# Third stage of a two-layer encoder: the samples' output tile moved to third place and spread over four partition quarters, scaling in halves, half of each norm's first pass on other engines

**Profiler page.** How to read it: one execution, slowest core, us unless ns; L and a number is a source line. 1 busy time by engine, 2 the same in 40 slices (tenths; PEclk the granted TensorE clock), 3 DMA queues, 4 the chain that set the end, 5 groups by cost and what they waited for, 6 DMA issues and landing times.

```text
span 1253.6 us, 20941 instructions; the slowest of 8 cores (1243.0 to 1253.6 us)
## 1 busy us (share of the span) xinstructions
PE 1135.1 (91%) x7168; PEld 624.3 (50%) x7168; DVE 600.5 (48%) x1117; ACT 447.2 (36%) x928; POOL 352.5 (28%) x343
## 2 busy tenths in 40 slices
PE   2899989899899877799999999999999999559996
PEld 1554444444444433344456666666666666424442
DVE  1321257557467645387651223223223225559997
ACT  1221145245356445133231222222222222547674
POOL 1320122122122222100000344333444337135564
PEclk9999999999899887799999999999999999879998
DMA  9895675405505400974338499765667755882234
GB/s 134 137 168 79 95 110 68 56 13 68 68 1 68 62 7 3 236 191 156 147 81 126 80 151 134 121 113 91 99 103 117 116 95 107 135 220 80 110 109 168
DMA packets 104307, 132.41 MB, mean 106 GB/s; under 512 B 6574, under 2 KB 93230, under 8 KB 99150
## 3 DMA queue, kind: packets, MB, share of 16 engines
q0 software_dynamic: 66448, 69.54, 41.3%
q1 hardware_dynamic: 37756, 61.54, 16.3%
HBM read 172.03 MB, written 29.70 MB: 161 GB/s over the span
## 4 chain that ended last, share of the span: by engine, by line
PE 75%; DVE 8%; DMA 7%; issue 5%; ACT 4%; POOL 0%; DVEq 0%; SPq 0%; ACTq 0%; POOLq 0%
PE psA L602 25%; PE pa L722 9%; PE pb L722 9%; PE pg L722 9%; PE pC L705 8%; PE pc L734 5%; PE pE L809 3%; DMA xb<-xcat 3%; DMA cs<-cst 2%; PE pS L619 2%; PE pOD L637 1%; DMA x32c<-xcat 1%; DVE x32e L1005 1%; DVE zt L1215 1%; DVE rD L1117 1%
## 5 line engine op out<-in xcount | busy, mean ns | idle before, releaser
L602 PE MATMUL psA<-W,B 128*128 128x512 bf16 x896 | 213.8, 397 | 14.4 <-ACT B L824 12.0
L602 PEld LDWEIGHTS psA<-W,B 128*128 128x128 bf16 x896 | 87.8, 101 | 126.1 <-issue 37.9
L1326 POOL TENSOR_TENSOR E<-cmask,wpolys 128x1152 bf16<-128x1152 bf16 x64 | 133.8, 2121 | 3.0 <-PE pc L734 2.7
L602 PE MATMUL psA<-B,W 128*128 128x512 bf16 (+1 forms) x768 | 131.0, 326 | 2.4 <-DVE SG L1095 2.4
L722 PE MATMUL pa<-x1T,cw 128*128 128x368 bf16 (+1 forms) x768 | 125.8, 316 | 0.3 <-issue 0.3
L722 PE MATMUL pb<-x1T,cw 128*128 128x368 bf16 (+1 forms) x768 | 125.8, 316 | 0.0
L722 PE MATMUL pg<-x1T,cw 128*128 128x368 bf16 (+1 forms) x768 | 125.5, 316 | 0.0
L1294 POOL TENSOR_TENSOR B<-og,SG 128x256 bf16<-128x256 f32 (+1 forms) x76 | 48.0, 632 | 197.7 <-DVE og L1121 163.4
L809 PE MATMUL pE<-Wk,G 128*128 128x512 bf16 x448 | 97.7, 379 | 3.0 <-DVE x32e L1005 3.0
L705 PE MATMUL pC<-W,B 128*128 128x512 bf16 x432 | 97.6, 383 | 2.5 <-POOL B L1294 2.5
L722 PEld LDWEIGHTS pb<-x1T,cw 128*128 128x128 bf16 x768 | 74.7, 97 | 42.3
(11 more groups left out here) (150 smaller groups left out, 1464.6 us busy)
## 6 DMA issues: line engine op xcount, KB each, us to landing
cw<-cwin POOLq DMA_DIRECT2D x16, 1536.0 KB, 18.2
W<-wina POOLq DMA_DIRECT2D x20, 1024.0 KB, 17.1
x32c<-xcat SPq DMA_DIRECT2D x9, 1024.0 KB, 6.0
x1s<-x32c SPq DMA_DIRECT2D x9, 1024.0 KB, 3.9
x32e<-x1s SPq DMA_DIRECT2D x8, 1024.0 KB, 5.0
y_p<-x32e SPq DMA_DIRECT2D x8, 1024.0 KB, 4.1
W<-waout POOLq DMA_DIRECT2D x3, 2048.0 KB, 18.8
xb<-xcat POOLq DMA_DIRECT2D x10, 512.0 KB, 11.1
```

The lines of the kernel that those rows point to most:

```text
L602: ins = pe.matmul(psA[c % 2][:, 0:cols], lhsT=lhsT(kk), rhs=rhs(kk), start=(kk == 0), stop=(kk == 15))
L1326: pool.tensor_tensor(out=E4[k % NE][:], in0=cmask[:].unsqueeze(1).broadcast_to([128, 36, 32]), in1=wpoly[:, k, :].unsqueeze(2).broadcast_t ...
```

**Timings so far.**

| | before |
|---|---|
| time, median of 3 (range) | 1255.83 us (1254.05 to 1256.16) |
| profiled execution: its time, span of the slowest core | 1254.64 us, 1253.6 us |
| granted TensorE clock, mean of each core | 0.960 to 0.964 |
| busy over the span: PE, VectorE, ScalarE, GpSimd | 91%, 48%, 36%, 28% |
| of 20 us from 1180 to 1200: PE, VectorE, ScalarE, GpSimd | 19.29, 18.64, 17.10, 12.92 us |

**Reference program.**

```python
def conv_tail(u_padded, g, w_dw, b_dw, ln_g, ln_b, w_out):
    c = lax.conv_general_dilated(u_padded, w_dw...)          # causal depthwise, width 31
    c = layer_norm(c + b_dw, ln_g, ln_b)                     # over 2048 channels
    return (jax.nn.silu(c) * jax.nn.silu(g)) @ w_out         # 2048 x 2048
...
xp = layer_norm(DEEPNORM_ALPHA * xp + yp, post_ln_g[i], post_ln_b[i])   # prompt, 8192 frames
xs = layer_norm(DEEPNORM_ALPHA * xs + ys, post_ln_g[i], post_ln_b[i])   # samples, 16 x 16 frames
```

**Modification.**

1. The sample tile goes from fifth to third place. Its four column groups are written to the four partition quarters of one bank, with the column group as the innermost loop, so its residual, statistics and result are 128 x 512 and no longer 32 x 2048. The statistics of the four quarters are joined by one small matmul with `gmask`. Its residual comes in, and its result goes out, in 8 transfers each; gain and bias for it come in another layout (`lnGs`, `lnBs`).
2. `scaled` works on halves of the channels (128 x 1024), tile 0 apart; the sample tile's part is two instructions on a buffer of its own, ahead of tile 0's norm.
3. For tiles 0 to 7 the subtract-and-gain pass covers only the first 1024 columns on VectorE. The other 1024 get bias and scale in one ScalarE instruction and the gain by a new GpSimd multiplication ahead of the bias.

```diff
-TILES_E = [(0, 0), (0, 1), (1, 0), (1, 1), None, (2, 0), (2, 1), (3, 0), (3, 1)]
+TILES_E = [(0, 0), (0, 1), None, (1, 0), (1, 1), (2, 0), (2, 1), (3, 0), (3, 1)]
...
+            if tile is None:
+                pe.wait_ge(h_pool, 4 * n + 4)
+                pe.wait_ge(ze_dve, 4 * n - 3)
+                for kk in range(16):
+                    for cg in range(4):
+                        ins = pe.matmul(pE[0][32 * cg:32 * cg + 32, :], lhsT=hs[:, kk, :],
+                                        rhs=Wk[kk][:, cg * 512:(cg + 1) * 512], start=(kk == 0), stop=(kk == 15))
+                ins.then_inc(ye_pe, 4)
+                continue
...
+                if n == 3 and cg == 1:
+                    pe.wait_ge(gm_dve, 1)
+                    pe.wait_ge(smp_dve, 2)
+                    pe.matmul(pR[0][:, 0:2], lhsT=gmask[:], rhs=mve[:], start=True, stop=True).then_inc(smp_pe, 1)
...
+        def finish(n):          # ScalarE
+            if TILES_E[n] is None:
+                act.wait_ge(smp_dve, 6)
+                act.activation(out=x32e[n % 3][:, 0:512], in_=x32e[n % 3][:, 0:512], func=AF.Copy,
+                               scale=rstds[:, 0:1]).then_inc(sce_act, 1)
+            else:
+                act.wait_ge(ste_dve, 4 * n + 4)
+                act.activation(out=x32e[n % 3][:, 0:1024], in_=x32e[n % 3][:, 0:1024], func=AF.Copy,
+                               scale=rstde[:, 0:1])
+                act.wait_ge(nmr_dve, full(n) + 1)
+                act.activation(out=x32e[n % 3][:, 1024:2048], in_=x32e[n % 3][:, 1024:2048], func=AF.Identity,
+                               bias=nmr[:, 0:1], scale=rstde[:, 0:1]).then_inc(sce_act, 1)
...
-        dve.scalar_tensor_tensor(out=zb[0:m, :], in0=zb[0:m, :], scalar=mv[0:m, 0:1], in1=lnG[0:m, :],
+        w = 1024 if used is not None and n < 8 else 2048
+        dve.scalar_tensor_tensor(out=zb[0:m, 0:w], in0=zb[0:m, 0:w], scalar=mv[0:m, 0:1], in1=lnG[0:m, 0:w],
                                  op0=OP.subtract, op1=OP.mult).then_inc(st_dve, 1)
...
         if used is not None and n < 8:
+            dve.wait_ge(st_dve, 4 * n + 4)
+            dve.scalar_tensor_tensor(out=nmr[:], in0=mv[:, 0:1], scalar=-1.0, in1=rstd[:], op0=OP.mult,
+                                     op1=OP.mult).then_inc(nmr_dve, 1)
             return
...
+            parts = 4 if n == 0 else 2          # scaled
+            w = 16 // parts
+            for q in range(parts):
...
+                dve.tensor_tensor(out=z[:, cs, :], in0=Cn[:, cs, s, fs], in1=r.unsqueeze(1).broadcast_to([128, w, 128]),
+                                  op=OP.mult).then_inc(zm_dve, 4 // parts)
+                dve.wait_ge(zm_dve, 4 * n + (q + 1) * (4 // parts))
+                dve.tensor_tensor(out=z[:, cs, :], in0=z[:, cs, :], in1=mr.unsqueeze(1).broadcast_to([128, w, 128]),
+                                  op=OP.subtract).then_inc(zs_dve, 4 // parts)
...
+        scaled(2)               # the sample tile, ahead of the loop
+        def sample_sums(n):
+            x = x32e[n % 3]
+            dve.wait_ge(ye_pe, 4 * n + 4)
...
+            dve.scalar_tensor_tensor(out=x[:, 0:512], in0=x[:, 0:512], scalar=ALPHA, in1=pE[0][:], op0=OP.mult,
+                                     op1=OP.add).then_inc(ze_dve, 4)
+            dve.wait_ge(ze_dve, 4 * n + 4)
+            dve.bn_stats(out=stte[:, 0, :], in_=x[:, 0:512]).then_inc(ste_dve, 4)
...
         for n, tile in enumerate(TILES_E):
+            if tile is None:
+                sample_sums(n)
+                continue
+            if n + (3 if n < 2 else 2) < 9:
+                scaled(n + (3 if n < 2 else 2))
+            if n == 3:
+                sample_norm(2)
...
+            pool.tensor_tensor(out=x32e[n % 3][:, 1024:2048], in0=x32e[n % 3][:, 1024:2048], in1=lnGe[:, 1024:2048],
+                               op=OP.mult).then_inc(gn_pool, 1)
+            pool.wait_ge(gn_pool, full(n) + 1)
+            pool.tensor_tensor(out=x32e[n % 3][:], in0=x32e[n % 3][:], in1=lnBe[:], op=OP.add).then_inc(ne_pool, 1)
```

More of the change, by code:

```diff
@@ L208, in build_nc @@
     onesb, _ = sb("onesb", [128, 64], BF)
+    oPM = top["at"]
     pmask, _ = sb("pmask", [128, 4, 128], F32)
@@ L342, in build_nc @@
     ut_sb, _ = sb("ut_sb", [64, 2048], F32, oW)
+    zsm, _ = sb("zsm", [128, 16, 4, 16], F32, oW + 8192)
     lnBe, _ = sb("lnBe", [128, 2048], F32, oW)
@@ L348, in build_nc @@
         x32e.append(t)
+    lnGs, _ = sb("lnGs", [128, 512], F32, oB1 + 32768)
+    lnBs, _ = sb("lnBs", [128, 512], F32, oPM)
+    gmask, ps_ = sb("gmask", [128, 128], F32, oB2 + 35840)
+    mvs, ps_ = sb("mvs", [128, 2], F32, ps_)
+    sds, ps_ = sb("sds", [128, 1], F32, ps_)
+    nmr, ps_ = sb("nmr", [128, 1], F32, ps_)
+    rstds, ps_ = sb("rstds", [128, 1], F32, ps_)
+    assert ps_ <= oW
     stte, p = sb("stte", [128, 4, 6], F32, p)
@@ L435, in build_nc @@
     ut_pe, ut_act = sem("ut_pe"), sem("ut_act")
+    nmr_dve, gn_pool = sem("nmr_dve"), sem("gn_pool")
+    lns_ld, gm_dve, smp_dve, smp_pe = sem("lns_ld"), sem("gm_dve"), sem("smp_dve"), sem("smp_pe")
     EV, EVAC = stage_a()
@@ L456, in phases, with full @@
         return ap[:, 0:4 * n].rearrange("p (s t) -> p s t", s=4)
+    def full(n):
+        return n if n < 2 else n - 1
     def xe_loaded(n):
-        return 16 * (n // 3 + 1) + (16 if n % 3 == 1 and n >= 4 else 0)
+        return 16 * (n // 3 + 1) + (112 if n % 3 == 2 else 0)
     def sync_engine():
@@ L537, in load_xe @@
             if TILES_E[n] is None:
-                sp.dma_start(out=x32e[n % 3][0:16, :], in_=x1s[1088:1104, :]).then_inc(xe_ld[n % 3], 16)
-                sp.dma_start(out=x32e[n % 3][16:32, :], in_=x1s[1120:1136, :]).then_inc(xe_ld[n % 3], 16)
+                for cg in range(4):
+                    for b in range(2):
+                        sp.dma_start(out=x32e[n % 3][32 * cg + 16 * b:32 * cg + 16 * b + 16, 0:512],
+                                     in_=x1s[1088 + 32 * b:1104 + 32 * b, 512 * cg:512 * cg + 512]
+                                     ).then_inc(xe_ld[n % 3], 16)
             else:
@@ L550, in store_y @@
             if TILES_E[n] is None:
-                sp.dma_start(out=y_s[0], in_=x32e[n % 3][0:16, :]).then_inc(y_st[n % 3], 16)
-                sp.dma_start(out=y_s[1], in_=x32e[n % 3][16:32, :]).then_inc(y_st[n % 3], 16)
+                for cg in range(4):
+                    for b in range(2):
+                        sp.dma_start(out=y_s[b, :, 512 * cg:512 * cg + 512],
+                                     in_=x32e[n % 3][32 * cg + 16 * b:32 * cg + 16 * b + 16, 0:512]
+                                     ).then_inc(y_st[n % 3], 16)
             else:
@@ L573, in sync_engine @@
         sp.dma_start(out=lnBe[:], in_=plbd[1]).then_inc(lnb_ld, 16)
+        sp.wait_ge(mr_dve, 4)
+        for cg in range(4):
+            for dst, src in ((lnGs, plgd), (lnBs, plbd)):
+                sp.dma_start(out=dst[32 * cg:32 * cg + 32, :], in_=src[1, 0:32, 512 * cg:512 * cg + 512]
+                             ).then_inc(lns_ld, 16)
         for n in range(9):
@@ L952, in swish @@
         def swish(n):
+            if TILES_E[n] is None:
+                act.wait_ge(zs_dve, 4 * n + 4)
+                for ct in range(16):
+                    ins = act.activation(out=zsm[:, ct, :, :], in_=zsm[:, ct, :, :], func=AF.Silu,
+                                         bias=clb[:, ct:ct + 1], scale=clg[:, ct:ct + 1])
+                ins.then_inc(sw_act, 4)
+                return
+            z = zt[full(n) % 2]
             for q in range(4):
-                act.wait_ge(zs_dve, 4 * n + (4 if TILES_E[n] is None else q + 1))
-                w = 64 if TILES_E[n] is None else 128
+                act.wait_ge(zs_dve, 4 * n + (q + 1 if n == 0 else 2 * (q // 2) + 2))
                 for ct in range(4 * q, 4 * q + 4):
-                    ins = act.activation(out=zt[n % 2][:, ct, 0:w], in_=zt[n % 2][:, ct, 0:w], func=AF.Silu,
+                    ins = act.activation(out=z[:, ct, :], in_=z[:, ct, :], func=AF.Silu,
                                          bias=clb[:, ct:ct + 1], scale=clg[:, ct:ct + 1])
@@ L961, in y_deviation @@
         def y_deviation(n):
[L962 to L965, removed]
+            if TILES_E[n] is None:
+                act.wait_ge(smp_dve, 4)
+                act.activation(out=sds[:], in_=mvs[:, 1:2], func=AF.Sqrt, bias=epst[:], scale=-1.0).then_inc(sde_act, 1)
+            else:
+                act.wait_ge(ste_dve, 4 * n + 2)
+                act.activation(out=sde[:], in_=mve[:, 1:2], func=AF.Sqrt, bias=epst[:], scale=1.0).then_inc(sde_act, 1)
         act.activation(out=warm[:], in_=epst[:], func=AF.Ln)
@@ L983, in scalar_engine @@
         act.activation(out=rs[:], in_=m2s[:], func=AF.Exp, scale=-0.5).then_inc(rs_act, 1)
+        def finish(n):
+            if TILES_E[n] is None:
+                act.wait_ge(smp_dve, 6)
+                act.activation(out=x32e[n % 3][:, 0:512], in_=x32e[n % 3][:, 0:512], func=AF.Copy,
```

(109 more changed lines are left out.)

**Effect.** The edit hardly moved the run time (+0.18%).

The changed kernel takes 1256.72 us (median of 18 runs) against 1254.92 us for the kernel before (median of 18): the ratio is 1.0018, with a 95% interval of 1.0011 to 1.0025. It is slower by about 2.3 us, where a gain of 6.5 us was forecast. Ratios here leave out disturbed runs, which take up to 200 us longer; medians hold all runs.

A forecast was written before the change was run, and what follows sets the result against it. The prediction took TensorE and VectorE, both nearly full in the last 130 us, as the bound. It summed -10.5 + 2.5 + 3 - 1.5 to about -6.5 us, giving 1249.5 us, range 1245 to 1256.5 us.

The forecast's parts named there:

- The sample tile on four quarters: Sample tile on TensorE: 64 matmuls over four column quarters side by side, 13.97 us to about 3.5, gain up to 10.5.
- VectorE's lighter tile: VectorE per tile: scaling about 0.6 us less, half a gain pass about 1.1 less; 14 us falls to about 12.4.
- The late start: Before tile 0's norm: the sample's scaling and the mask now stand there, so tile 1 starts about 2.5 us later.
- The wait behind the sample tile: Behind the shortened sample tile: TensorE waits about 3 us for VectorE to finish tile 1.
- the extra hold: VectorE slipping in between GpSimd's two instructions: held 1 to 2 us more a tile, hidden by TensorE's lead.
- The tail: Behind TensorE's last matmul: the time to the kernel's end was to keep its length.
- The strongest way to the other side: Gain pass waits 4 to 5 us in most tiles, TensorE up to 8 behind sample tile: 1258 us; slower overall 0.12.
- the four waits of the kernel before that are gone: Gaps between the later tiles on TensorE: closing them was to save 1.5 us.

**Why the prediction was wrong.**

The main cause: VectorE's new one-column product of mean and reciprocal deviation (it serves the half of each norm that the change gave to ScalarE and GpSimd) has both operands in SBUF, and it stood still while GpSimd added a bias, 4.20 us right in front of the instruction that lets TensorE go on behind the sample tile and 4.22 us in front of the last tile. With nothing but its second operand moved to PSUM the product took 0.15 us each time and the kernel 1251.31 us, a ratio of 0.9959 (0.9942 to 0.9977) to the kernel before, against 1.0018 for the change as made: a difference of 0.59%, or 7.4 us. The whole miss, from a forecast gain of 6.5 us to a loss of 2.3, is 8.8 us.

- **The sample tile on four quarters** of the partitions was to save up to 10.5 us on TensorE. Right: 3.64 us in place of 13.97. The Trainium skill says in "TensorEngine Tiling (Array Packing)", section Key Properties, that different tiles of the array can load weights and multiply in parallel; this trace agrees, with those 3.64 us. But in the change as made the gain bought almost no time. With the same 64 matmuls ordered one quarter after the other the tile took 11.45 us, 7.8 us more, yet TensorE ended only 1.2 us later, and the kernel's ratio was 1.0020 (1.0006 to 1.0035), not to be told from 1.0018. With the quarters in turn VectorE, not TensorE, decided when the next tile could start: it freed the bank 5.6 us after the sample tile's last matmul (1149.94 to 1155.57).
- **VectorE's lighter tile** (scaling in halves, half a gain pass) was to take 12.4 us in place of 14. Nearly right: 13.1 us from one tile's statistics to the next's where nothing was held (1135.19 to 1148.31), and 1.215 us for each half of the scaling.
- **The late start** of tile 1, by the sample's scaling and the mask that now stand in front, was forecast as 2.5 us. Right: it was 2.6. Tile 1 began 9.6 us after the samples' mean product on VectorE, 7.0 before. Not in the sum was what followed TensorE's 8.01 us of waiting there (0.82 before, where tile 0 ended 4.6 us later against that product): the granted clock fell to 0.50, and tile 1 took 15.97 us, 2.0 more.
- **The wait behind the sample tile**, for VectorE to finish tile 1, was forecast as 3 us. It was 5.89 (5.48 to 6.51 over the eight cores), and the step that failed is the sentence that, if VectorE slips in between GpSimd's multiplication and addition, "the extra hold is 1 to 2 us a tile, which TensorE's lead hides". VectorE did slip in with its gain pass (1.91 us). The forecast looked at that pass alone and gave the product, which comes next, no duration. It met nearly the whole addition: 4.20 us. Over the seven tiles the two were held 2.8 us a tile on average (16.5 and 13.4 us in all, where seven of the shortest would be 9.0 and 1.1). Nor had TensorE any lead there: it had run out of work with the short sample tile, and the forecast itself had it waiting there. In the later tiles the lead did hide the holds, a gain pass of 5.07 us among them: on the slowest core TensorE went through the last 352 matmuls without a wait. Behind the 5.89 us the clock fell to 0.50 again, and the first half of the next tile took 9.99 us; with that wait filled by matmuls of no use it took 7.07, and the kernel's ratio fell to 0.9996 (0.9986 to 1.0006).
- **The tail** "keeps its length": wrong. From TensorE's last matmul to the end it was 13.8 us, 11.0 before. The held product made VectorE late for the last tile, by 0.6 us at its statistics, and delayed ScalarE's second half of tile 7, so that GpSimd's addition for tile 7 ran into the last gain pass: 4.60 us in place of 2.35. With the product's operand in PSUM the tail was 11.0 or 11.1 us on five cores; on three it was 12.1, for there GpSimd's addition still met the last gain pass (3.45 us on the slowest core).
- **The strongest way to the other side** was that the gain pass waits for GpSimd's whole multiplication and addition, 4 to 5 us in most tiles. It named the right engine and the right hold, but the wrong instruction: of seven halved gain passes one took 5.07 us and the others 1.28 to 3.18. That its time, 1258 us, came nearer than the forecast is luck in part.

The sum, as measured on the slowest cores: -10.3 for the sample tile, +2.6 for the start, +2.0 and +2.9 for the lower clock behind the two waits, +5.9 for the new wait, -3.55 for the four waits of the kernel before that are gone (0.44, 0.19, 1.41, 1.51; forecast as 1.5) make -0.5 us at TensorE's end; with +2.8 in the tail that is +2.3 us, which is what the ratio shows. The kernel with the product's operand in PSUM, 5.1 us faster than the kernel before by its ratio, comes near the forecast gain of 6.5; in part that is luck too, for the 2.0 us of lower clock at tile 1, which the forecast left out, and the 2.05 us that the closed waits gave beyond their forecast cancel.

The hold itself was to be read in the profile before: the gain pass took 2.35 us alone and 6.57 us across an addition. What had to be asked is which other instructions share its kind of operands. The Trainium skill states it in "SBUF — State Buffer", section Who interferes with whom: a VectorE instruction with two SBUF inputs contends with a GpSimd instruction that reads SBUF, and the ports that the two share are an exclusive lock. This trace agrees, for an instruction of one column: it took 4.20 us, and ended 0.01 us after the addition; the residual's addition and the scaling, with an operand in PSUM, ran at their usual 0.67 and 1.22 us beside GpSimd's work.

With the split of the norm undone as a whole the kernel took 1253.89 us, a ratio of 0.9985 (0.9970 to 0.9999): the held gain pass of tile 1 (4.19 us) then left a wait of 3.89 us. The split is worth having, but only with a product that does not wait.

Open: how much of the start's 2.6 us and of tile 1's 2.0 us is paid in the end, for no run took them away.

**What to carry to other kernels.**

Before moving work to GpSimd, list every VectorE instruction with two SBUF operands that can fall beside it, the one-column ones too: its duration can be its own plus what is left of GpSimd's instruction (4.22 us for 0.16 here). If one of them stands in front of a bank's release, give it an operand in PSUM or put it behind. And a matmul stage made shorter pays only as far as the engine that frees its next bank is ahead; otherwise it turns into a wait, and the wait may take the clock with it (2.9 us here).

**What the runs showed of the hardware.**

- An instruction on 128 x 1 elements took between 0.16 and 4.22 us, by whether GpSimd was inside an addition; a reciprocal of one column just in front of it, with a single operand, took 0.15 us under the same addition.
- The hold works both ways: GpSimd's addition took 5.30 us, not 4.51, when it began while VectorE's gain pass was running.
- Behind waits of TensorE of 8.01, 5.89 and 3.89 us the granted clock stood at 0.50 for several us; behind one of 1.97 us, half a tile took 7.07 us, the full speed. The lower level came at the end of the wait (1.00 in its first 4 us, 0.74 in the next 2) and fell on the work behind it.
- 64 matmuls of 32 columns took 3.64 us when neighbours went to different quarters, 11.45 us when sixteen in a row went to one, and 13.97 us when all went to the same quarter. Why the second is not as long as the third stays open.
